# A reordered recurrence: ScalarE's copies, VectorE's next-head factors, and unused products in the last head

## The chip, the cores and the metric

The kernel is one program on one core of a Trainium2 chip. The metric is device time in microseconds (us) for one execution of the whole program. In the profile PE is TensorE's matmuls, PEld its weight loads, DVE is VectorE, ACT is ScalarE, POOL is GpSimd and SP is the engine that issues the weight transfers.

## The reference, cut to what matters

Two layers of a mixed block (state-space branch, convolution branch, differential attention) are followed by one hybrid layer, whose second half is the part changed here: eight heads of a gated recurrence over 512 positions, in both directions, with a state of 128 x 128.

```python
f = lb + (1 - lb) * sigmoid(f_logit)          # per head, both directions
S_t = diag(f_t) @ S_{t-1} + (1 - f_t) v_t^T   # o_t = S_t^T q_t
o_hg = rmsnorm(o_fw + o_bw, g_hg)
y_hg = o_hg * silu(hg)
h = h + rmsnorm(concat([y_att, y_hg]) @ w_out, g_post)
```

All matrices are fp32, x is 512 x 2048 and the input weights of the hybrid layer make 72 column blocks of 128.

## The kernel before, in words

A *unit* is one block of 128 output columns of a weight matrix: 16 row tiles k, and for each of them three products on 512 positions (the weight and the activation are each split in a rounded part and a remainder: `w_lo*h_hi`, `w_hi*h_lo`, `w_hi*h_hi`), 48 matmuls at L433. The weights of a unit arrive by SP, GpSimd splits them (L2584, L2586) in four pieces, and units alternate between two weight buffers and two PSUM banks, so that a unit's bank must be copied out (`evac`, L1025 on ScalarE) before the unit after next starts. Each engine's instructions stand in an order written out by hand; engines meet only by semaphores.

The recurrence is `recurrent()` in the functions of TensorE, ScalarE and VectorE. Head j (0 to 7) is computed while TensorE also runs the five units whose results head j+1 (and the output gate of j) need: `rec_after(j)` lists them, and a *quarter* is a quarter of a unit, 12 matmuls. For a head the positions are cut in four chunks of 128. Products between chunks are `far(j)` (L845). Inside a chunk the 128 x 128 matrix is built in eight *levels* of halves 64, 32, 16, 8, 4, 2, 1 and 0 (level 0 to 7). For level n:

- VectorE subtracts cumulated logarithms (`decays(j, n)`, L2423, issued one level ahead),
- ScalarE takes the exponentials (`decays(j, n)`, L1576),
- VectorE multiplies them into query and key factors, `rec_lq` (L2434) and `rec_lk` (L2436); level 7 has no decay and one addition (L2440),
- TensorE multiplies these: L858 for levels 0 and 1, L863 for levels 2 to 7.

VectorE's level n waits until TensorE has done level n-2, since the factors have two buffers. After level 7, TensorE runs eight quarters, then `combine(j)` (L870) and `far(j+1)`, two quarters and level 0 of the next head; in the last head, whose only unit is the gate, it is one quarter in place of two. In the meantime the gates of head j+1 are made: ScalarE's `rec_gates` is a sigmoid (L1423), VectorE's `rec_gates` turns it into the key factors `rec_kd` (L2268), ScalarE copies the query unit (`evac(u2)`, L1025), takes its tanh (L1430) and the logarithms (`rec_logs`, L1436, which wait for `rec_kd`), and VectorE then does the cumulated sums (`rec_sums`, L2284 and L2288), the rest, the diagonal blocks, the far factors, the normalisation of head j-1 (`finish`) and the first levels of head j+1. The names u0, u1 and u2 in ScalarE's order are the first three units of `rec_after(j)`.

Of the kernel before, what the change touches and what calls it, by code (L numbers as in the profile page):

```python
# [15 lines left out]
P = 128  # L16
# [399 lines left out]
def tensor_engine(nc, m, s):  # L416
# [406 lines left out]
    def recurrent():  # L823
        q = m.rec
        leave("rec")

        def values_in(j):
            t.wait_ge(*act.at("evac", UNIT["hv", 2, j]))
            if j:
                t.wait_ge(*act.at("oT", 3, j - 1))  # L830
            for c in range(NC):
                mm = t.transpose(bank[2][:, CS[c]], m.raw[3][:, CS[c]], m.ident)
            mm.then_inc(*pe.inc("vt", 3, j))

        def far(j):
            Q = lambda d, c: q.lq[d][:, CS[c]]
            K = lambda d, c: q.lk[d][:, CS[c]]
            q2 = q.small
            pairs = [(0, 1, 0, Q(0, 1)), (0, 2, 0, q2[:, 0, :]), (0, 3, 0, q2[:, 2, :]), (1, 2, 0, Q(0, 2)),
                     (1, 3, 0, q2[:, 1, :]), (2, 3, 0, Q(0, 3)), (1, 0, 1, Q(1, 0)), (2, 1, 1, Q(1, 1)),  # L840
                     (2, 0, 1, q2[:, 3, :]), (3, 2, 1, Q(1, 2)), (3, 1, 1, q2[:, 4, :]), (3, 0, 1, q2[:, 5, :])]
            t.wait_ge(*dve.at("fk", j))
            t.wait_ge(*act.at("q2", j))
            for src, dst, d, rhs in pairs:
                mm = t.matmul(bank[3 + src][:, CS[dst]], K(d, src), rhs, start=True, stop=True)  # L845
            mm.then_inc(*pe.inc("far", j))

        def level(j, n):
            h, b = HALVES[n], n % 2
            qq = q.lq[b] if h else q.qs  # L850
            t.wait_ge(*dve.at("lev", j, n))
            if n == 2:
                t.wait_ge(*act.at("vtok", 3, j))
            for c in range(NC):
                o = c * P
                if h >= 32:
                    for x in range(0, P, 2 * h):
                        mm = t.matmul(bank[3 + c][x:x + 2 * h, o + x:o + x + 2 * h], q.lk[b][:, o + x:o + x + 2 * h],  # L858
                                      qq[:, o + x:o + x + 2 * h], start=True, stop=True)
                else:  # L860
                    for x in range(0, P, 32):
                        at = (n - 2) % 3 * P + c * 32
                        mm = t.matmul(bank[2 if n < 5 else 7][x:x + 32, at:at + 32], q.lk[b][:, o + x:o + x + 32],  # L863
                                      qq[:, o + x:o + x + 32], start=True, stop=True)
            mm.then_inc(*pe.inc("level", j, n))

        def combine(j):
            t.wait_ge(*act.at("near", j))
            for c in range(NC):
                mm = t.matmul(bank[2][:, :], q.vtok[:, c, :], q.am[c], start=(c == 0), stop=(c == NC - 1))  # L870
            mm.then_inc(*pe.inc("o", 3, j))

        def finish(j):
            t.wait_ge(*act.at("osq", 3, j))
            t.matmul(bank[7][:, :], m.ones, q.th[0][:, :], start=True, stop=True).then_inc(*pe.inc("ms", "rec", j))

        def freeing(name, part):
            size = KT // 4
            if part == 0:
                begin(UNIT[name])  # L880
            mm = tiles(UNIT[name], part * size, part * size + size)
            mm.then_inc(*pe.inc("read", 2, part))

        for j in range(7):
            us = rec_after(j)
            if j == 0:
                quarters(us, 0, 4)
            far(j)
            quarters(us, *((4, 5) if j == 0 else (0, 2)))
            level(j, 0)  # L890
            values_in(j)
            if j:
                finish(j - 1)
                quarters(us, 2, 4)
            level(j, 1)
            quarters(us, *((5, 6) if j == 0 else (4, 6)))
            level(j, 2)
            quarters(us, 6, 8)
            level(j, 3)
            quarters(us, 8, 9)  # L900
            level(j, 4)
            quarters(us, 9, 11)
            level(j, 5)
            quarters(us, 11, 12)
            level(j, 6)
            level(j, 7)
            quarters(us, 12, 20)
            combine(j)
        gate, pair = ("hg", 2, 7), (("wo", 2, 0), ("wo", 2, 1))
        far(7)  # L910
        freeing(gate, 0)
        level(7, 0)
        values_in(7)
        finish(6)
        level(7, 1)
        freeing(gate, 1)
        level(7, 2)
        level(7, 3)
        freeing(gate, 2)
        level(7, 4)  # L920
        level(7, 5)
        unit(gate, 3, 4)
        level(7, 6)
        level(7, 7)
        behind(pair, ("out", 2), 0, 4)
        combine(7)
        behind(pair, ("out", 2), 4, 6)
        finish(7)
        behind(pair, ("out", 2), 6, KT)
# [82 lines left out]
def scalar_engine(nc, io, m, s):  # L1012
# [8 lines left out]
    def evac(name, dst):  # L1021
        u = UNIT[name]
        a.wait_ge(*s.unit.at(u))
        a.wait_ge(*act.now())
        a.activation(dst, bank[BANK[u]][:, :], ACT.Copy).then_inc(*act.inc("evac", u))  # L1025
# [493 lines left out]
    def recurrent():  # L1519
# [11 lines left out]
        def values_in(j):  # L1531
            a.wait_ge(*pe.at("vt", 3, j))
            a.wait_ge(*act.now())
            a.activation(q.vtok[:, :, :], chunks(bank[2][:, :]), ACT.Copy).then_inc(*act.inc("vtok", 3, j))
# [35 lines left out]
        def decays(j, n):  # L1570
            h, ex = HALVES[n], q.ex[n % 2]
            a.wait_ge(*dve.at("diff", j, n))
            for half, scale in ((0, -1.0), (1, 1.0)):
                at = ex[:, :, :].rearrange("p r (m x) -> p r m x", x=2 * h)[:, :, :, half * h:half * h + h]
                a.wait_ge(*act.now())
                a.activation(at, at, ACT.Exp, scale=scale).then_inc(*act.inc("decay", j, n))  # L1576
# [28 lines left out]
        for j in range(7):  # L1605
            u0, u1, u2, u3 = rec_after(j)[0:4]
            if j:
                output(j - 1)
            else:
                evac(u0, m.raw[0])  # L1610
            decays(j, 1)
            values_in(j)
            if j:
                evac(u0, m.raw[0])
            decays(j, 2)
            decays(j, 3)
            evac(u1, m.raw[1])
            decays(j, 4)
            decays(j, 5)
            decays(j, 6)  # L1620
            rec_gates(j + 1)
            evac(u2, m.raw[2])
            rec_query(j + 1)
            rec_logs(j + 1)
            if j:
                rstd_ln(j - 1)
                rstd_exp(j - 1)
            gather(j)
            far(j + 1)
            near(j)  # L1630
            far_small(j + 1)
            decays(j + 1, 0)
            evac(u3, m.raw[3])
            open_gate(j)
# [136 lines left out]
def vector_engine(nc, m, s):  # L1771
# [492 lines left out]
    def rec_gates(j):  # L2264
        v.wait_ge(*act.at("sigmoid", j))
        for d in range(2):
            v.wait_ge(*dve.now())
            v.tensor_scalar(m.rec.kd[j % 2][:, d, :], m.rec.gx[:, d, :], m.less_lb[:, d, j:j + 1], m.one_lb[:, d, j:j + 1],  # L2268
                            ALU.mult, ALU.add).then_inc(*dve.inc("kd", j))
# [11 lines left out]
    def rec_sums(j):  # L2281
        v.wait_ge(*act.at("logf", j))
        v.wait_ge(*dve.now())
        v.tensor_scalar(m.rec.gx[:, :, :], m.rec.gx[:, :, :], LOG_FLOOR, None, ALU.max).then_inc(*dve.inc())  # L2284
        for d in range(2):
            for c in range(NC):
                v.wait_ge(*dve.now())
                v.tensor_tensor_scan(m.rec.cum[:, d, c, 1:P + 1], m.ones, m.rec.gx[:, d, CS[c]], 0.0, ALU.mult,  # L2288
                                     ALU.add).then_inc(*dve.inc())
# [113 lines left out]
    def recurrent():  # L2403
# [70 lines left out]
        for j in range(7):  # L2474
            level(j, 0)
            level(j, 1)
            if j:
                mean(j - 1)
                if j > 1:
                    gate(j - 2)  # L2480
                open_gate(j - 1)
            level(j, 2)
            level(j, 3)
            level(j, 4)
            level(j, 5)
            rec_gates(j + 1)
            level(j, 6)
            level(j, 7)
            rec_sums(j + 1)
            rec_rest(j + 1)  # L2490
            blocks(j)
            rec_query(j + 1)
            far(j + 1)
            decays(j + 1, 0)
            if j:
                finish(j - 1)
# [270 lines left out]
```

## Time and profile before

| | |
|---|---|
| time before | 3124.18 us, median of 3 runs (3119.71 to 3124.83) |
| profiled execution | 3115.12 us, its span from first to last instruction 3113.5 us |
| TensorE busy (PE) | 2999.8 us, 96% of the span |
| VectorE, ScalarE, GpSimd busy | 57%, 32%, 64% |
| mean granted TensorE clock | 0.988 |
| chain that ended last | PE 76%, DVE 11%, ACT 5%, POOL 4% |
| transfers | 298.66 MB, mean 96 GB/s |

The profile is of one execution. A share of the span is a mean over stages: TensorE is busy nearly everywhere, and where it is not, the row of the first matmul after the gap names what it waited for. A granted clock of 1.00 is 2.4 GHz and one of 0.50 is 1.2 GHz; a value between is a mean over a stretch that has both.

### The profile page before, as it was taken

What the parts mean: (1) busy time and instruction counts of PE and PEld (TensorE: products, weight loads), DVE (VectorE), ACT (ScalarE), POOL (GpSimd) and SP (SyncE); (2) the same over time, 40 slices, a digit from 0 to 9 for tenths busy, and PEclk for the clock granted to TensorE, in tenths of its full rate; (3) what the DMA queues carried; (4) which work ended last, traced back from release to release, by engine and by line L of the source; (5) the groups of instructions that cost most, each with busy time, mean ns of one, the idle gap of its engine ahead of it and who ended that gap; (6) DMA issues with size and microseconds to landing.
All of it is one profiled execution on the core that took longest, in us unless ns stands there. A gap on an engine that the chain in (4) does not pass through costs nothing.

```text
span 3113.5 us, 39486 instructions
## 1 busy us (share of the span) xinstructions
PE 2999.8 (96%) x15184; PEld 2355.1 (76%) x15184; DVE 1760.7 (57%) x2350; ACT 1000.8 (32%) x1712; POOL 1986.1 (64%) x1860
## 2 busy tenths in 40 slices
PE   8999999999999999999999999999999999899997
PEld 5887777788778878777877777777777777687686
DVE  7645887751474569777217433335787778800512
ACT  6344123320134331334013232324444444411422
POOL 6666676576676656756767555556577776666374
PEclk9999999999999999999999999999999999999998
DMA  5322222233223322222422222222122212242222
GB/s 209 109 102 102 83 100 75 81 141 135 106 85 109 108 83 100 87 78 75 176 104 97 98 71 83 72 83 73 68 70 80 82 69 82 77 146 95 68 86 90
DMA packets 59339, 298.66 MB, mean 96 GB/s; under 512 B 6512, under 2 KB 7408, under 8 KB 29200
## 3 DMA queue, kind: packets, MB, share of 16 engines
q1 hardware_dynamic: 36960, 251.67, 23.0%
q10 hardware_dynamic: 22192, 44.48, 4.2%
q8 instruction: 120, 1.97, 0.3%
q14 instruction: 67, 0.55, 0.1%
HBM read 274.04 MB, written 16.84 MB: 93 GB/s over the span
## 4 chain that ended last, share of the span: by engine, by line
PE 76%; DVE 11%; ACT 5%; POOL 4%; issue 2%; DMA 1%; ACTq 1%; DVEq 0%; POOLq 0%
PE bank L433 66%; POOL w_lo L2586 3%; POOL w_hi L2584 1%; DVE rec_ex L2423 1%; PE bank L777 1%; DMA w_raw<-in_wall 1%; ACT att_sc L1313 1%; PE bank L786 1%; PE bank L794 1%; PE bank L870 1%; DVE rec_lk L2436 1%; DVE att_sc L2164 1%; ACT rec_ex L1576 1%; PE bank L957 1%; PE bank L845 1%
## 5 line engine op out<-in xcount | busy, mean ns | idle before, releaser
L433 PE MATMUL bank<-h_hi,w_lo 128*128 128x512 f32 x3712 | 1503.6, 405 | 25.3 <-POOL w_lo L2586 15.8
L433 PE MATMUL bank<-h_hi,w_hi 128*128 128x512 f32 x3712 | 1456.2, 392 | 0.0
L433 PE MATMUL bank<-h_lo,w_hi 128*128 128x512 f32 x3712 | 1453.7, 392 | 0.0
L2586 POOL TENSOR_TENSOR w_lo<-w_raw,w_hi 128x512 fp32r<-128x512 f32 x928 | 1304.3, 1405 | 77.4
L2584 POOL TENSOR_SCALAR w_hi<-w_raw 128x512 fp32r<-128x512 f32 x928 | 705.0, 760 | 1014.9 <-PE bank L433 926.9
L433 PEld LDWEIGHTS bank<-h_hi,w_lo 128*128 128x128 f32 x3712 | 702.4, 189 | 232.6 <-issue 49.4
L433 PEld LDWEIGHTS bank<-h_hi,w_hi 128*128 128x128 f32 x3712 | 701.1, 189 | 151.2
L433 PEld LDWEIGHTS bank<-h_lo,w_hi 128*128 128x128 f32 x3712 | 702.7, 189 | 147.1 <-issue 10.6
L1025 ACT ACTIVATE raw<-bank 128x512 f32<-128x512 f32 x148 | 88.6, 598 | 393.1 <-PE bank L433 354.1
L2089 DVE SCALAR_TENSOR_TENSOR bank<-cfm_up,par,bank 128x512 f32<-128x512 f32 x232 | 175.4, 756 | 8.3
L1796 DVE TENSOR_TENSOR sumsq<-sumsq,bank 128x512 f32<-128x512 f32 x80 | 55.0, 688 | 179.4 <-ACT bank L1709 145.2
L2250 DVE TENSOR_TENSOR xT<-bank,xT 128x512 f32<-128x512 f32 x32 | 22.1, 692 | 218.6 <-PE bank L433 218.1
L2423 DVE TENSOR_TENSOR rec_ex<-rec_cum 128x512 f32<-128x512 f32 x112 | 131.1, 1170 | 3.8
L1403 ACT ACTIVATE bank<-xT 128x512 f32<-128x512 f32 x32 | 19.3, 602 | 267.7 <-DVE xT L2250 267.7
L1576 ACT ACTIVATE rec_ex<-rec_ex 128x512 f32<-128x512 f32 x112 | 72.5, 647 | 73.2 <-DVE rec_ex L2423 68.9
L1483 ACT ACTIVATE band_sc<-band_sc,band_sm 128x512 f32<-128x512 f32 x64 | 46.3, 723 | 131.4 <-DVE band_sm L2376 130.4
L2434 DVE TENSOR_TENSOR rec_lq<-rec_ex,rec_qs 128x512 f32<-128x512 f32 x56 | 53.8, 961 | 54.2 <-ACT rec_ex L1576 45.1
L2373 DVE CUSTOM_DVE_ANT_0 band_sc<-bank,band_con 128x512 f32<-128x512 f32 x64 | 44.3, 692 | 62.9 <-PE bank L777 56.6
L1994 DVE TENSOR_TENSOR ssd_xdd<-bank,ssd_cur 128x512 f32<-128x512 f32 x16 | 11.1, 692 | 109.4 <-PE bank L535 109.4
L1836 DVE SCALAR_TENSOR_TENSOR h_lo<-xT,par,h_hi 128x512 fp32r<-128x512 f32 x48 | 53.8, 1122 | 30.1 <-ACT h_hi L1055 27.6
L1313 ACT ACTIVATE att_sc<-att_sc,att_sm 128x128 f32<-128x128 f32 (+3 forms) x64 | 36.1, 563 | 69.8 <-DVE att_sm L2167 68.2
L2401 DVE TENSOR_TENSOR xT<-bank,band_gz 128x512 f32<-128x512 f32 x8 | 5.5, 692 | 91.9 <-PE bank L794 91.8
(368 smaller groups left out, 2731.2 us busy)
## 6 DMA issues: line engine op xcount, KB each, us to landing
w_raw<-in_wall SPq DMA_DIRECT2D x230, 1024.0 KB, 4.9
x_scratch<-xT ACTq DMA_DIRECT2D x12, 1024.0 KB, 5.2
xT<-x_scratch ACTq DMA_DIRECT2D x12, 1024.0 KB, 8.9
ssd_abc<-acs_scratch ACTq DMA_DIRECT2D x16, 512.0 KB, 3.7
first_xin<-in_x SPq DMA_DIRECT2D x4, 1024.0 KB, 10.6
out<-last_z SPq DMA_DIRECT2D x4, 1024.0 KB, 4.1
w_raw<-in_wall SPq DMA_DIRECT2D x8, 256.0 KB, 9.8
att_tq<-att_uq ACTq DMA_DIRECT2D x32, 64.0 KB
```

The costliest lines, as they stand in the source:

```text
L433: mm = t.matmul(bank[BANK[u]][:, :], w[:, CS16[k]], h[:, k, :], start=(k == 0 and w is m.w_lo[b]), stop=(k == KT - 1 and w is m.w_hi[b] an ...
L1025: a.activation(dst, bank[BANK[u]][:, :], ACT.Copy).then_inc(*act.inc("evac", u))
L1313: a.activation(q.sc[b][c][:, 0:w], q.sc[b][c][:, 0:w], ACT.Exp, scale=0.125, bias=sm[:, 2 + c:3 + c], accum_out=sm[:, 4 + c:5 + c]).then_i ...
L1483: a.activation(sc[hh][:, :], sc[hh][:, :], ACT.Exp, scale=0.125, bias=sm[:, 2 + hh:3 + hh], accum_out=sm[:, 4 + hh:5 + hh]).then_inc(*act. ...
L1576: a.activation(at, at, ACT.Exp, scale=scale).then_inc(*act.inc("decay", j, n))
L1796: v.tensor_tensor(m.sumsq[:, :], m.sumsq[:, :], sq, ALU.add).then_inc(*dve.inc(*name))
L1836: v.scalar_tensor_tensor(m.h_lo[:, j, :], m.xT[:, j, :], gain(m, stage)[:, j:j + 1], m.h_hi[:, j, :].bitcast(F32), ALU.mult, ALU.subtract) ...
L2089: v.scalar_tensor_tensor(dst, q.up[:, k:k + T], w[:, k:k + 1], acc[:, :], ALU.mult, ALU.add).then_inc(*dve.inc("uc", l, c))
L2423: v.tensor_tensor(halves(ex[:, :, :], d, h, 1 - 2 * d), of, edge, ALU.subtract).then_inc(*dve.inc("diff", j, n))
L2434: v.tensor_tensor(q.lq[b][:, :], ex[:, 1, :], q.qs[:, :], ALU.mult).then_inc(*dve.inc())
L2584: g.tensor_scalar(m.w_hi[b][:, part], m.w_raw[b][:, part], 1.0, 1.0, ALU.mult, ALU.mult).then_inc(*s.hi.inc(u, n))
L2586: g.tensor_tensor(m.w_lo[b][:, part], m.w_raw[b][:, part], m.w_hi[b][:, part].bitcast(F32), ALU.subtract).then_inc(*s.lo.inc(u, n))
```

## The change

Three edits, all in the recurrence. On ScalarE the copies of u0 and u1 change places with one level's exponentials each. On VectorE the key factors of the next head move from before level 6 to behind level 7. On TensorE the last head gets 14 and 12 products of two constants, whose results nobody reads, into a bank that is free.

```diff
@@ tensor_engine, recurrent(), last head
+        def keep_running(n):
+            spare = bank[BANK[UNIT["hg", 2, 6]]]
+            t.wait_ge(*act.at("evac", UNIT["hg", 2, 6]))
+            for _ in range(n):
+                t.matmul(spare[:, 0:P], m.ident, m.ones, start=True, stop=True)
...
         level(7, 2)
+        keep_running(14)
         level(7, 3)
         freeing(gate, 2)
         level(7, 4)
+        keep_running(12)
         level(7, 5)
@@ scalar_engine, recurrent(), heads 0 to 6
             decays(j, 1)
             values_in(j)
+            decays(j, 2)
             if j:
                 evac(u0, m.raw[0])
-            decays(j, 2)
             decays(j, 3)
+            decays(j, 4)
             evac(u1, m.raw[1])
-            decays(j, 4)
             decays(j, 5)
             decays(j, 6)
             rec_gates(j + 1)
@@ vector_engine, recurrent(), heads 0 to 6
             level(j, 5)
-            rec_gates(j + 1)
             level(j, 6)
             level(j, 7)
+            rec_gates(j + 1)
             rec_sums(j + 1)
```

VectorE before, at the end of head 6's levels (`rec_lq` and `rec_lk` in pairs are levels 5 and 6, L2440 is level 7, `rec_kd_166` is head 7's key factor):

```order
L2423 TENSOR_TENSOR rec_ex_151<-rec_cum 128x256x2 x2
L2434 TENSOR_TENSOR rec_lq_157<-rec_ex_152,rec_qs 128x512
L2436 TENSOR_TENSOR rec_lk_159<-rec_ex_152,rec_kd_155 128x512
L2268 TENSOR_SCALAR rec_kd_166<-rec_gx,less_lb,one_lb 128x512 x2
L2434 TENSOR_TENSOR rec_lq_156<-rec_ex_151,rec_qs 128x512
L2436 TENSOR_TENSOR rec_lk_158<-rec_ex_151,rec_kd_155 128x512
L2440 TENSOR_TENSOR rec_lk_159<-rec_kd_155 128x512
L2284 TENSOR_SCALAR rec_gx<-rec_gx 128x1024
```

The same place in the changed kernel (its lines stand nine further down):

```order
L2432 TENSOR_TENSOR rec_ex_151<-rec_cum 128x256x2 x2
L2443 TENSOR_TENSOR rec_lq_157<-rec_ex_152,rec_qs 128x512
L2445 TENSOR_TENSOR rec_lk_159<-rec_ex_152,rec_kd_155 128x512
L2443 TENSOR_TENSOR rec_lq_156<-rec_ex_151,rec_qs 128x512
L2445 TENSOR_TENSOR rec_lk_158<-rec_ex_151,rec_kd_155 128x512
L2449 TENSOR_TENSOR rec_lk_159<-rec_kd_155 128x512
L2277 TENSOR_SCALAR rec_kd_166<-rec_gx,less_lb,one_lb 128x512 x2
L2293 TENSOR_SCALAR rec_gx<-rec_gx 128x1024
```

The two key factors, with their wait for ScalarE's sigmoid, went from ahead of level 6 to just ahead of the sums.

ScalarE before, in head 6, from the copy of the values on (`raw_61` is u0's copy, `raw_62` is u1's; the exponentials on `rec_ex` are levels 2 to 6 in order):

```order
L1534 ACTIVATE rec_vtok<-bank 128x512
L1025 ACTIVATE raw_61<-bank 128x512
L1576 ACTIVATE rec_ex_151<-rec_ex_151 128x32x16 x2
L1576 ACTIVATE rec_ex_152<-rec_ex_152 128x64x8 x2
L1025 ACTIVATE raw_62<-bank 128x512
L1576 ACTIVATE rec_ex_151<-rec_ex_151 128x128x4 x2
L1576 ACTIVATE rec_ex_152<-rec_ex_152 128x256x2 x2
L1576 ACTIVATE rec_ex_151<-rec_ex_151 128x512 x2
```

And in the changed kernel:

```order
L1543 ACTIVATE rec_vtok<-bank 128x512
L1585 ACTIVATE rec_ex_151<-rec_ex_151 128x32x16 x2
L1034 ACTIVATE raw_61<-bank 128x512
L1585 ACTIVATE rec_ex_152<-rec_ex_152 128x64x8 x2
L1585 ACTIVATE rec_ex_151<-rec_ex_151 128x128x4 x2
L1034 ACTIVATE raw_62<-bank 128x512
L1585 ACTIVATE rec_ex_152<-rec_ex_152 128x256x2 x2
L1585 ACTIVATE rec_ex_151<-rec_ex_151 128x512 x2
```

Each copy moved behind one level: u0's behind level 2's exponentials, u1's behind level 4's.

TensorE in the last head, between level 2 and level 3 (`rec_lq_156` and `rec_lq_157` are the two levels' factors, `con` holds the constants):

```order
 L433 MATMUL bank<-h_hi,w_hi_55 128x512
 L863 MATMUL bank<-rec_lq_156,rec_lk_158 32x32 x16
+L915 MATMUL bank<-con 128x128 x14
 L863 MATMUL bank<-rec_lq_157,rec_lk_159 32x32 x16
 L433 MATMUL bank<-h_hi,w_lo_57 128x512
```

The products stand ahead of level 3's, which wait for VectorE; twelve more stand in the same way between levels 4 and 5.

## Rows read from the trace of the kernel before

**Rows 1.** Stretches from one head's level 0 on TensorE to the next head's.
```profile
core 0: us, PE busy (x) PEld busy (x) DVE busy (x) ACT busy (x) POOL busy (x), PEclk, DMA share, GB/s
2244.14:2315.11 70.97, 68.87 (x495) 54.26 (x494) 55.17 (x55) 31.96 (x52) 49.79 (x40) 0.98 0.21 72
...
2526.53:2595.84 69.31, 67.28 (x495) 53.13 (x494) 55.53 (x58) 31.92 (x52) 48.81 (x40) 1.00 0.23 77
```

**Rows 2.** TensorE's waits in heads 0 to 6: total us, times, longest us.
```profile
PE bank L863 <- DVE rec_lk L2436: 10.1, 13, 1.0
PE bank L863 <- DVE rec_lk L2440: 4.0, 7, 0.6
```

**Rows 3.** TensorE's order of time, head 6: start, us, work, [idle before <-releaser].
```profile
2595.84 1.05 PE L858 MATMUL bank<-rec_lq,rec_lk 128*128 128x128 f32 x8
...
2619.87 0.46 PE L863 MATMUL bank<-rec_lq,rec_lk 128*32 128x32 f32 x32 [0.55 <-DVE rec_lk L2436]
2625.93 0.46 PE L863 MATMUL bank<-rec_lq,rec_lk 128*32 128x32 f32 x32
2630.30 0.46 PE L863 MATMUL bank<-rec_lq,rec_lk 128*32 128x32 f32 x32 [0.97 <-DVE rec_lk L2436]
```

**Rows 4.** VectorE's order of time in head 6, from level 0's factors on.
```profile
2593.89 1.67 DVE L2436 TENSOR_TENSOR rec_lk<-rec_ex,rec_kd 128x512 f32<-128x512 f32 x1
...
2605.76 0.69 DVE L2434 TENSOR_TENSOR rec_lq<-rec_ex,rec_qs 128x512 f32<-128x512 f32 x1 [3.43 <-ACT rec_ex L1576]
...
2618.11 0.69 DVE L2434 TENSOR_TENSOR rec_lq<-rec_ex,rec_qs 128x512 f32<-128x512 f32 x1 [2.77 <-ACT rec_ex L1576]
...
2627.43 1.13 DVE L2268 TENSOR_SCALAR rec_kd<-rec_gx,less_lb,one_lb 128x512 f32<-128x512 f32 x2 [1.60 <-ACT rec_gx L1423]
...
2630.35 0.92 DVE L2440 TENSOR_TENSOR rec_lk<-rec_kd 128x512 f32<-128x512 f32 x1
2633.79 1.15 DVE L2284 TENSOR_SCALAR rec_gx<-rec_gx 128x1024 f32<-128x1024 f32 x1 [2.52 <-ACT rec_gx L1436]
```

**Rows 5.** ScalarE's order of time in head 6.
```profile
2603.69 0.60 ACT L1025 ACTIVATE raw<-bank 128x512 f32<-128x512 f32 x1 [5.73 <-PE bank L433]
...
2629.37 0.60 ACT L1025 ACTIVATE raw<-bank 128x512 f32<-128x512 f32 x1 [1.98 <-PE bank L433]
...
2632.08 1.67 ACT L1436 ACTIVATE rec_gx<-rec_gx,lb,one_lb 128x512 f32<-128x512 f32 x2
```

**Rows 6.** VectorE from head 7's sums to its level 0.
```profile
2633.79:2664.86 31.07, 28.82 (x133) 22.66 (x131) 29.38 (x29) 16.92 (x31) 24.89 (x22) 1.00 0.19 68
```

**Rows 7.** VectorE's last factor for level 0 of heads 1 and 5.
```profile
2240.11 0.98 DVE L2436 TENSOR_TENSOR rec_lk<-rec_ex,rec_kd 128x512 f32<-128x512 f32 x1
...
2524.03 0.98 DVE L2436 TENSOR_TENSOR rec_lk<-rec_ex,rec_kd 128x512 f32<-128x512 f32 x1
```

**Rows 8.** TensorE's order of time in the last head.
```profile
2657.04 0.38 PE L845 MATMUL bank<-rec_lq,rec_lk 128*128 128x128 f32 x2
...
2659.63 0.48 PE L433 MATMUL bank<-h_hi,w_lo 128*128 128x512 f32 x1
...
2664.92 1.16 PE L858 MATMUL bank<-rec_lq,rec_lk 128*128 128x128 f32 x8 [2.30 <-DVE rec_lk L2436]
...
2677.10 0.66 PE L863 MATMUL bank<-rec_lq,rec_lk 128*32 128x32 f32 x32 [3.79 <-DVE rec_lk L2436]
...
2686.47 0.65 PE L863 MATMUL bank<-rec_lq,rec_lk 128*32 128x32 f32 x32 [2.91 <-DVE rec_lk L2436]
```

**Rows 9.** Stretches of the last head, from level 0 to level 7.
```profile
2662.50:2669.40 6.90, 4.05 (x19) 2.36 (x20) 6.59 (x7) 2.82 (x5) 4.34 (x4) 0.75 0.44 154
2669.40:2676.20 6.80, 3.91 (x60) 2.92 (x58) 6.29 (x8) 4.45 (x5) 2.67 (x2) 1.00 0.00 0
2676.20:2683.00 6.80, 5.90 (x44) 4.34 (x44) 6.32 (x10) 2.82 (x3) 0.00 (x0) 0.50 0.00 1
2683.00:2689.85 6.85, 3.94 (x72) 3.09 (x72) 6.31 (x7) 1.85 (x3) 2.52 (x2) 0.75 0.01 2
```

## The prediction

> **What bounds the kernel now.** I read the page first: TensorE is busy for 96% of the span, so only stages in which it waits, or runs at its lower clock, can give time. Then the recurrence, stretch by stretch from one head's level 0 to the next's [rows 1]. Heads 3 and 5 take 69.3 us at clock 1.00 (one of the two stands there). Heads 1, 2 and 4 take 71.0 us at 0.98 (one of the three stands there): in them TensorE fell to 1.2 GHz for a while behind levels 6 and 7, and that is the 1.7 us more. The waits of heads 0 to 6 add up to 10.1 + 4.0 us [rows 2]; in each head 0.55 before level 4 (six heads), 0.97 before level 6, and 4.0 / 7 = 0.57 before level 7, all for VectorE [rows 2, 3]. The last head has the long ones, 2.30, 3.79 and 2.91 us [rows 8], and 1.2 GHz in most of what follows them [rows 9].
>
> Why VectorE is late is read from its own waits. Before levels 2 and 4 it idles 3.43 and 2.77 us for ScalarE's exponentials, though it had delivered the differences earlier [rows 4]: ScalarE sat in front of a copy, 5.73 us, until TensorE had done the unit [rows 5]. Before level 6 it idles 1.60 us for ScalarE's sigmoid and spends 1.13 us on the next head's key factors [rows 4].
>
> **The copies.** With level 2's exponentials ahead of u0's copy and level 4's ahead of u1's, most of 3.43 and 2.77 us goes from VectorE's wait. Level 4 on TensorE misses its factors by 0.55 us, so that wait goes wholly: 6 x 0.55 = 3.3 us. The copies lose nothing: u0's waits for TensorE until 2603.69, long after the exponentials would be done, and the next user of the bank comes a unit later.
>
> **The next head's factors.** Level 6's two products move ahead by 1.60 + 1.13 us. TensorE's 0.97 goes, and level 7's 0.57 with it: its addition needs TensorE's level 5, which starts at 2625.93 [rows 3], and takes 0.92 us [rows 4], so it can be ready near 2628, while TensorE has a quarter to do until about 2629.3. That is 1.54 us per head for TensorE. What stands behind the moved factors is the logarithms: they start at 2632.08, after u2's copy (2629.37), a tanh and a table load [rows 5]. The factors would end about 1.1 us after the addition, near 2629, so some 3 us of cover are left, and the sums do not start later.
>
> But neither do they start earlier. They hang on u2's copy, which TensorE sets. From the sums to level 0's last factor VectorE is busy for 29.38 of 31.07 us [rows 6], with gaps only between instructions. So **what is late next is level 0 of the next head**. In head 6 that factor ends at 2593.89 + 1.67 = 2595.56, and TensorE uses it at 2595.84 [rows 3, 4]: 0.28 us in hand. Of the 1.54 us, a head without a clock fall keeps 0.28. In a head with one, TensorE comes later: head 5's factor is ready at 2524.03 + 0.98 = 2525.01 and used at 2526.53 [rows 1, 7], 1.52 us in hand, so the fall's 1.7 us is given back save for about 0.2. Head 1, whose chain has no earlier head to normalise, is ready at 2241.09 and used at 2244.14 [rows 1, 7]: the 1.54 us before it is kept whole. Head 7's level 0 waits 2.30 us already [rows 8], so nothing of head 6's 1.54 is kept. Sum: 1.54 + 3 x 1.52 + 2 x 0.28 = 6.7 us.
>
> **VectorE's chain itself** may become shorter. GpSimd splits weights as TensorE finishes units, and beside it VectorE's products take longer: the same kind of product took 1.67, 0.98 and 0.69 us [rows 4, 7]. TensorE comes to the end of a head about 1.5 us earlier against VectorE's chain, so GpSimd ends its splitting earlier and leaves VectorE alone in the last microseconds. Bounds from these rows: nothing, or 1.67 - 0.69 = 1.0 us for the last factor plus a little for the one ahead. I take 0.4, nearer to nothing because the same shift also brings GpSimd's start forward: 6 x 0.4 = 2.4 us.
>
> The Trainium skill (SBUF — State Buffer, "SBUF: two separate sides") has VectorE's two-input instructions and GpSimd take turns on one port pair, each held for a whole instruction. The durations above agree with that.
>
> **The unused products.** Twelve fp32 products of 128 columns and their issue take 2659.63 - 2657.04 = 2.59 us at full clock [rows 8], 0.216 us each. 14 take 3.0 us and 12 take 2.6 us, against waits of 3.79 and 2.91 us: at full clock they fit and delay nothing, and the stretch in which the 14 run had clock 1.00 [rows 9]. What they may give back is the 1.2 GHz behind: 6.8 us at 0.50 and 6.85 us at 0.75 [rows 9], 12 + 12 matmuls at L433 at about half speed. Most of that is no gain, because VectorE sets levels 4 and 5 there anyway (6.32 of 6.80 us busy). Only the quarter behind level 5 matters, since the output of the head follows it; a clock of 0.75 over 6.85 us is 3.4 us at half speed, which costs at most 1.7 us. Bounds 0 and 1.7 us; I take 0.8, since a rest of idle time stays behind each burst.
>
> **Sum.** 3.3 + 6.7 + 2.4 + 0.8 = 13.2 us. The profiled execution, 3115.1 us (span 3113.5 and 1.6 around it), would become 3101.9. It was 9 us faster than the median of the runs, 3124.2, and no row tells in which stage that lies; I take the same gain for both. Predicted median: 3124.2 - 13.2 = **3111.0 us**.
>
> **Rivals.**
>
> *Level 0 makes the clock fall instead.* The new wait before level 0 is 1.54 - 0.28 = 1.3 us where the clock did not fall and about 1.6 us where it did, less what the chain gains. 0.97 + 0.57 us with thin matmuls between them went with a fall in three heads of seven, and 2.30 us before head 7's level 0 with a clock of 0.75 around it [rows 9]. If each of heads 1 to 6 falls, that costs up to 6 x 1.7 = 10 us of the 13.2, about 3121 us. Against it: the new wait is one piece, with full-size matmuls on both sides. Chance 0.16.
>
> *The chain gains a full 1.3 us.* Then TensorE does not wait at level 0 at all, a head takes 69.3 - 0.55 - 1.54 = 67.2 us, and the five heads between levels 0 of heads 1 and 6 save 3 x 3.8 + 2 x 2.1 = 15.6 us; with head 0's 2.1, 0.6 to 1.3 of head 6 and up to 1.7 at the end about 20 us, 3104 us. The 1.67 us product speaks for it, and GpSimd's equal total work against it. Chance 0.13.
>
> *The three falls have another cause and stay.* Then 3 x 1.52 us fall away, and the gain is 8.6 us, 3115.6 us. The Trainium skill (TensorE: Matmul & The Clock Gate, "Why this matters for your kernels") asks only that gaps between bursts stay under about 3 us; by that rule the gaps of levels 6 and 7 could not lower the clock. The trace speaks against it: the falls come right behind them, and a fall follows the 2.30 us wait too. Chance 0.08.
>
> *The sums start later, and it is slower.* If ScalarE's sigmoid or the addition came late, the key factors, now behind level 7, would hold up the logarithms, and with them 31 us of VectorE and the next level 0, seven times. It decides once the factors end later than about 2632 in head 6's time; each microsecond past that costs 7 us, so 2.8 us past it turn 13.2 us of gain into a loss of 6.4, 3130.6 us. Against it are the 3 us of cover worked out above, and that VectorE reaches level 6 earlier. Chance 0.04.
>
> **How the numbers follow.** My forecast has 0.59; the rivals in their order 0.16, 0.13, 0.08 and 0.04. 0.2% of 3124 us is 6.2 us, and the runs of before lie 5.1 us apart, so that a smaller difference can hardly be told from no change. Faster: the forecast, the full chain gain, the other cause for the most part, and the milder half of the first rival: 0.82. Same: the rest of these, 0.13. Slower: 0.05. The forecast's own range is a gain of 8 to 18 us; to hold 8 in 10 it reaches to the chain's full gain plus the spread of a median, 3102, and toward the first rival, 3119.
>
> **What would show it.** Right, if: no L863 row names VectorE in heads 0 to 6; L858 rows of heads 2 to 7 carry waits near 1 us for `rec_lk`; VectorE's 3.43 and 2.77 us waits are mostly gone; the sums start as before after u2's copy; heads 1 to 5 take 68 to 68.7 us each at clock 1.00; the last head's stretch from level 3 to 7 is near 1.00 and about a microsecond shorter. Wrong, if heads stay at 69 us or more with clocks under 1.00 (level 0's wait lowers the clock), or if a head comes near 67 us (the chain shortened), or if the 14 products push level 3.

## The result, and the profile after

| | before | changed |
|---|---|---|
| median | 3124.51 us (4 runs, 3119.71 to 3126.65) | 3095.36 us (4 runs, 3094.91 to 3095.85) |
| profiled execution | 3115.12 us, span 3113.5 | 3095.04 us, span 3093.4 |
| mean granted clock | 0.988 | 0.992 |

The ratio of the runs is 0.9908, with a 95% interval of 0.9896 to 0.992; the medians lie 29 us apart. The profiled executions lie 20.1 us apart, and only these can be followed through the trace. Where the other 9 us lie is a question of the kernel before, and the first experiment takes it up. One later run of the kernel before had a mean clock of 0.847 and took 3362.33 us; it counts in no range and no ratio below, only in its session's median (3115.37 us, 3115.2 without it).

The 20.1 us by stages: level 0 of head 0 comes 2.8 us earlier (2176.59 against 2179.41; ahead of the recurrence the lower clock held for 20.5 us in this execution and for 27.3 us in that of before). From there to level 0 of head 7 it is 468.27 us against 485.51, **17.2 us less**. From that level 0 until the output's units run without a gap it is 39.67 against 41.24 us, 1.6 less, and 1.5 are lost behind it, where this execution has one fall of the clock, 267 us behind that level 0, that the other has not.

Heads 2, 5 and 6 of the changed kernel, level 0 to level 0, in the columns of [rows 1], and below them VectorE's stretch from head 6's sums to its level 0:

```profile
2306.42:2374.07 67.65, 67.26 (x495) 53.01 (x495) 55.83 (x58) 31.97 (x52) 47.64 (x40) 1.00 0.23 79
2509.33:2576.97 67.64, 67.25 (x495) 53.01 (x495) 55.82 (x58) 31.98 (x52) 47.65 (x40) 1.00 0.23 79
2576.97:2644.86 67.89, 64.53 (x483) 50.76 (x483) 56.08 (x58) 31.96 (x52) 49.15 (x42) 1.00 0.22 79
...
2546.77:2576.91 30.14, 29.81 (x137) 23.49 (x135) 28.45 (x29) 16.93 (x31) 23.42 (x20) 1.00 0.22 73
```

All heads from 1 on now take 67.5 to 67.9 us at clock 1.00, where [rows 1] had 69.3 to 71.0. The last line answers to [rows 6], one head earlier; before, the same stretch took 31.05 us:

```profile
2564.51:2595.56 31.05, 31.05 (x143) 24.84 (x143) 29.36 (x29) 16.93 (x31) 24.32 (x21) 1.00 0.20 68
```

TensorE's waits in the recurrence from 2180 us on, the last head included:

```profile
PE bank L858 <- DVE rec_lk L2445: 7.9, 7, 3.4
PE bank L863 <- DVE rec_lk L2445: 3.4, 3, 1.4
PE bank L433 <- DVE h_lo L1825: 1.0, 1, 1.0
```

and the same in TensorE's order of time, at head 6's level 0, the last head's level 0 and its levels 3, 4 and 5:

```profile
2576.97 1.16 PE L858 MATMUL bank<-rec_lq,rec_lk 128*128 128x128 f32 x8 [0.38 <-DVE rec_lk L2445]
...
2644.86 1.52 PE L858 MATMUL bank<-rec_lq,rec_lk 128*128 128x128 f32 x8 [3.36 <-DVE rec_lk L2445]
...
2656.75 0.46 PE L863 MATMUL bank<-rec_lq,rec_lk 128*32 128x32 f32 x32 [0.54 <-DVE rec_lk L2445]
...
2661.57 0.46 PE L863 MATMUL bank<-rec_lq,rec_lk 128*32 128x32 f32 x32 [1.41 <-DVE rec_lk L2445]
...
2666.33 0.46 PE L863 MATMUL bank<-rec_lq,rec_lk 128*32 128x32 f32 x32 [1.43 <-DVE rec_lk L2445]
```

The waits of [rows 2] are gone from heads 0 to 6; all three L863 waits left are the last head's. In their place heads 2 to 6 wait 0.38 us at level 0, and head 7's level 0 waits 3.36 us where [rows 8] had 2.30 (the rest of the 7.9 us is 2.65 before level 1 of head 0, as long as before the change). This closes the account of a head: one without a fall went from 69.36 to 67.64 us, which is 0.55 + 0.98 + 0.57 us of waits less 0.38; one with a fall gives 1.7 us more.

VectorE in head 6, from level 5 to the sums:

```profile
2599.44 1.22 DVE L2443 TENSOR_TENSOR rec_lq<-rec_ex,rec_qs 128x512 f32<-128x512 f32 x1 [1.05 <-ACT rec_ex L1585]
2600.69 0.98 DVE L2445 TENSOR_TENSOR rec_lk<-rec_ex,rec_kd 128x512 f32<-128x512 f32 x1
...
2607.08 1.13 DVE L2449 TENSOR_TENSOR rec_lk<-rec_kd 128x512 f32<-128x512 f32 x1 [2.53 <-PE bank L863]
2608.32 1.13 DVE L2277 TENSOR_SCALAR rec_kd<-rec_gx,less_lb,one_lb 128x512 f32<-128x512 f32 x2
2614.40 0.81 DVE L2293 TENSOR_SCALAR rec_gx<-rec_gx 128x1024 f32<-128x1024 f32 x1 [4.95 <-ACT rec_gx L1445]
```

Beside [rows 4]: the 3.43 and 2.77 us for exponentials are gone (1.05 us is left, at level 5), and VectorE now waits 2.53 us for TensorE before level 7, not TensorE for it. The key factors don't wait for the sigmoid, and end 4.95 us ahead of the sums; the sums still hang on ScalarE's logarithms.

The last head between levels 2 and 6, in the columns of [rows 9]:

```profile
2649.34:2656.14 6.80, 6.80 (x80) 5.79 (x76) 6.26 (x9) 4.45 (x5) 2.75 (x2) 1.00 0.00 0
2656.14:2662.94 6.80, 4.85 (x85) 3.86 (x85) 6.39 (x8) 3.11 (x3) 2.33 (x2) 1.00 0.01 4
2662.94:2669.79 6.85, 5.42 (x77) 4.43 (x78) 6.27 (x8) 1.50 (x3) 0.00 (x0) 1.00 0.00 0
```

It stays at 1.00, where [rows 9] had 0.50 and 0.75 for two of such stretches. Both bursts end ahead of the factors: behind them TensorE still waits 0.54 us at level 3 and 1.43 at level 5.

### The profile page after: what moved, and what is told of

Same layout as the page of the kernel before. It is cut to its first block, busy times and chain, and to the rows that moved or that the text cites. A ratio compares the mean times of both kernels' runs of the same rounds, so it can differ in the third digit from the quotient of the medians.

```text
span 3093.4 us, 39590 instructions
## 1 busy us (share of the span) xinstructions
PE 2997.9 (97%) x15236; PEld 2355.2 (76%) x15236; DVE 1750.6 (57%) x2350; ACT 1000.6 (32%) x1712; POOL 1976.8 (64%) x1860
## 4 chain that ended last, share of the span: by engine, by line
PE 74%; DVE 16%; ACT 4%; POOL 3%; issue 2%; DMA 1%; ACTq 1%; DVEq 0%; POOLq 0%
PE bank L433 65%; POOL w_lo L2595 2%; DVE rec_ex L2432 1%; DVE rec_cum L2297 1%; PE bank L777 1%; POOL w_hi L2593 1%; ACT att_sc L1322 1%; PE bank L786 1%; PE bank L794 1%; DMA w_raw<-in_wall 1%; DVE newton L1796 1%; DVE newton L1798 1%; DVE bank L1899 1%; DVE att_sc L2173 1%; PE bank L966 1%
## 5 line engine op out<-in xcount | busy, mean ns | idle before, releaser
L433 PEld LDWEIGHTS bank<-h_lo,w_hi 128*128 128x128 f32 x3712 | 701.7, 189 | 146.2 <-issue 10.5
L2432 DVE TENSOR_TENSOR rec_ex<-rec_cum 128x512 f32<-128x512 f32 x112 | 116.8, 1043 | 3.8
L2445 DVE TENSOR_TENSOR rec_lk<-rec_ex,rec_kd 128x512 f32<-128x512 f32 x56 | 58.9, 1052 | 1.9
```

The lines of the kernel that those rows point to most:

```text
L433: mm = t.matmul(bank[BANK[u]][:, :], w[:, CS16[k]], h[:, k, :], start=(k == 0 and w is m.w_lo[b]), stop=(k == KT - 1 and w is m.w_hi[b] an ...
L2432: v.tensor_tensor(halves(ex[:, :, :], d, h, 1 - 2 * d), of, edge, ALU.subtract).then_inc(*dve.inc("diff", j, n))
L2445: v.tensor_tensor(halves(q.lk[b][:, :], 0, h, 0), halves(ex[:, :, :], 0, h, 0), halves(kd[:, :, :], 0, h, 1), ALU.mult).then_inc(*dve.inc( ...
```

## The experiments

Each was timed in turn with the kernel before on one chip; "before" below is its median in the same session. 0.2% is about what such a comparison can tell from no change.

**The kernel before, once more.** No edit.

> The kernel before once more, unchanged. The gain in the medians (29 us) is 9 us more than the gain between the two profiled executions (20 us). Theory A: in its timed executions TensorE falls to 1.2 GHz more often than in the profiled one; then the runs differ in granted clock, about 0.988 at 3115 us and 0.985 or less at 3124 us, since a fall of 3.4 us lowers the mean by 0.0005 and costs 1.7 us. Theory B: the clock has nothing to do with it; then all runs show 0.988 and differ by something else, such as transfers.

3116.32 us beside 3115.72 for the same program, ratio 1.0001 (0.9992 to 1.0011); the runs lie between 3112.5 and 3123.4, so the first four runs of before lay at the upper end of what this kernel takes. The longest runs have the lowest mean clocks (0.987 at 3121.5 and 3123.4 us), as the first theory would have it; but at 0.988 alone the runs of the kernel before that were timed together here reach from 3114.6 to 3122.0 us, so that falls are not the only reason. The profiled run, 3121.53 us, shows another. Two of its heads, without a fall and with one, and TensorE's waits in heads 0 to 6:

```profile
2311.50:2381.99 70.49, 67.28 (x495) 53.16 (x494) 57.00 (x58) 31.96 (x52) 48.29 (x40) 1.00 0.22 76
2381.99:2454.08 72.09, 68.86 (x495) 54.30 (x494) 58.27 (x58) 31.92 (x52) 49.17 (x40) 0.98 0.22 74
```
```profile
PE bank L863 <- DVE rec_lk L2436: 17.6, 13, 1.7
```

Of heads 1 to 5 all but one are 1.1 us longer than their like in [rows 1], and level 4 waits 1.68 us in all of heads 0 to 6, not 0.55. How that comes, VectorE and GpSimd show at level 4 of head 5. This run:

```profile
2547.34 1.16 DVE L2434 TENSOR_TENSOR rec_lq<-rec_ex,rec_qs 128x512 f32<-128x512 f32 x1 [2.78 <-ACT rec_ex L1576]
2547.34 0.62 POOL L2584 TENSOR_SCALAR w_hi<-w_raw 128x512 fp32r<-128x512 f32 x1
...
2548.53 1.64 DVE L2436 TENSOR_TENSOR rec_lk<-rec_ex,rec_kd 128x512 f32<-128x512 f32 x1
```

The execution of before that the prediction read:

```profile
2548.80 0.69 DVE L2434 TENSOR_TENSOR rec_lq<-rec_ex,rec_qs 128x512 f32<-128x512 f32 x1 [2.77 <-ACT rec_ex L1576]
2548.80 1.16 POOL L2584 TENSOR_SCALAR w_hi<-w_raw 128x512 fp32r<-128x512 f32 x1
2549.52 0.98 DVE L2436 TENSOR_TENSOR rec_lk<-rec_ex,rec_kd 128x512 f32<-128x512 f32 x1
```

Both engines start in the same hundredth of a microsecond: by the record GpSimd's split follows 2 to 3 ns behind VectorE's product in all seven heads of the first trace, 10 ns in all seven of the second. One gets through in its short time (0.62 or 0.69 us), the other takes 1.16 us, and when VectorE is second its next product is longer too: 1.13 us by which level 4 is later, 7.9 us over seven heads. The Trainium skill (SBUF — State Buffer, "SBUF: two separate sides") says that whichever of the two starts first holds the shared ports for the whole instruction. The two traces agree in that one gets through and the other is held up. In the second the first to start wins; in the first GpSimd wins, though the record has it start 2 to 3 ns later, so that the order is not shown there. So the kernel before has two courses, and a near tie decides between them: from level 0 of head 0 to level 0 of head 7 it is 492.52 us here and was 485.51, 7.0 us that cover the 6.4 by which this run is longer. Its runs in all sessions reach from 3109.9 to 3129.4 us, and in one session, that of the last experiment, all nine lie above 3118 us. That the longer runs without a profile took the longer course is inferred, not seen.

**The copies alone.** Kernel before, with the ScalarE part of the change only.

```diff
+            decays(j, 2)
             if j:
                 evac(u0, m.raw[0])
-            decays(j, 2)
             decays(j, 3)
-            evac(u1, m.raw[1])
             decays(j, 4)
+            evac(u1, m.raw[1])
```

> ScalarE's two exchanges alone. My step in the prediction: they take only level 4's waits, 3.3 us and whatever falls go with them, so about 3121 us, and the waits before levels 6 and 7 stay. Rival: they do most of the work by themselves, because VectorE and then ScalarE's sigmoid come some 3 us earlier, so that the key factors are done in time for level 6; then the L863 waits of all three levels are gone and the median is 3095 to 3102 us.

3097.74 us beside 3115.72, ratio 0.9946 (0.9934 to 0.9958). One head, and all of TensorE's waits for VectorE from 2185 us, in head 0, to the end of head 6:

```profile
2375.60:2443.23 67.63, 67.29 (x494) 53.03 (x495) 55.81 (x58) 31.97 (x52) 46.86 (x40) 1.00 0.23 79
```
```profile
PE bank L858 <- DVE rec_lk L2436: 1.9, 5, 0.4
```

The heads are those of the changed kernel, and not only level 4's wait is gone but those of levels 6 and 7 as well, with the key factors where they were. VectorE, no longer held at level 4, delivers the differences of the later levels earlier, so ScalarE does levels 5 and 6 in one go behind the copy and ends the sigmoid 26.6 us behind level 0 (2537.49 - 2510.86), where before it was 31.5 us (2627.38 - 2595.84). VectorE then waits for the sigmoid with time to spare.

**The factors alone.**

```diff
-            rec_gates(j + 1)
             level(j, 6)
             level(j, 7)
+            rec_gates(j + 1)
```

> VectorE's move of the key factors alone. My step: the waits before levels 6 and 7 go, level 4's 0.55 us stay, and level 0 of the next head waits instead: 6.7 us and part of the 2.4, about 3116 us. Rival (the moved factors take the falls with them, which are more numerous in the median): 3100 to 3108 us, with heads at 68 to 69 us and clock 1.00.

3105.2 us, ratio 0.9967 (0.9954 to 0.998). Waits in the same stretch:

```profile
PE bank L863 <- DVE rec_lk L2436: 6.1, 7, 1.7
PE bank L858 <- DVE rec_lk L2436: 1.9, 5, 0.4
```

Levels 6 and 7 are free, level 4 waits 0.55 us in five of the heads 0 to 6 and 1.67 in two: the tie again, both ways in one execution. Most heads take 68.2 us, and the stretch from the sums to level 0 is 30.1 us here too.

**The products alone.** Kernel before with `keep_running(14)` and `keep_running(12)` in the last head.

> The 14 and 12 unused products of the last head alone. My step: 0.8 us, between 0 and 1.7, so 3123 to 3125 us, with clock near 1.00 from level 3 to level 7 of the last head. Rival: the bursts run at half clock and push levels 3 and 5, 1 to 5 us slower.

3113.35 us, ratio 0.9995 (0.9987 to 1.0004): not to be told from no change. From level 0 of the last head to the end it is 447.47 us, in [rows 8] 448.54; in five other profiles without products it was 450.7 to 452.1, in two more 448.05 and 448.77. Much of this is one more fall of the clock, about 269 us behind that level 0, which those five have and the other three have not; it costs 1.4 to 1.6 us. Ahead of it the products do show: level 7 of the last head ends 25.6 to 26.1 us behind its level 0 in all six profiles with them, and 26.7 to 29.2 us in all eight without.

**The change without the products, and the whole change again.**

```diff
-        keep_running(14)
         level(7, 3)
...
-        keep_running(12)
         level(7, 5)
```

> Both reorderings without the unused products. If the moved factors add something to the copies, heads 1 to 5 are shorter than the 67.6 us that the copies give alone; if the two edits take the same waits, the time is that of the copies alone, 3097.7 us within 1 us, and the products account for the rest, 1 to 3 us.

> The changed kernel once more, beside the same runs of before as the others. The 24 later runs of the kernel before have a median of 3115.7 us, the first four had 3124.5. Theory: the kernel before wanders between 3110 and 3126 us and the changed one does not, so 3095 us within 1 us again and a true gain of 20 to 21 us. Rival: both were slower or faster by session, so this one moves as before did, to 3087 us.

3097.53 us (ratio 0.9946, 0.9929 to 0.9962) without them and 3096.81 (0.9942, 0.9928 to 0.9957) with them, beside 3115.37. In the medians the products are worth 0.7 us, if anything: the runs overlap. In the traces they are worth 1.1 us, from level 0 of the last head to the end of its level 7, in the kernel without them and in the changed one:

```profile
2647.24:2673.91 26.67, 19.75 (x258) 14.69 (x258) 24.33 (x27) 11.55 (x14) 7.09 (x6) 0.74 0.09 37
2644.86:2670.43 25.57, 22.18 (x310) 17.57 (x310) 23.81 (x27) 11.52 (x14) 6.75 (x6) 0.93 0.10 38
```

In these two executions the fall 267 us behind level 0, which only the changed kernel's has, takes that back. Copies with factors take what copies alone took, 18 us: **the factors add nothing to the copies**. And beside the median of before here, 3115.37 us, the change gives 18.6 us, not 29.

**Products in the gaps of levels 6 and 7.** Kernel before; `fill(j, n)` issues n products of 128 x 128 of two constants, which nobody reads, in heads 0 to 6.

```diff
             quarters(us, 11, 12)
+            fill(j, 4)
             level(j, 6)
+            fill(j, 2)
             level(j, 7)
```

> The kernel before with four unused products ahead of level 6 and two ahead of level 7 in heads 0 to 6, in the order of before: only the clock can change, since no wait gets shorter. If the falls behind levels 6 and 7 are the gaps' doing, heads have clock 1.00 and the median loses two to four falls of 1.7 us, 3109 to 3113 us, and the waits of 0.97 and 0.57 us are replaced by products. If the falls have another cause, they stay in two to four heads and the time is 3114 to 3117 us.

3112.91 us beside 3115.37, ratio 0.9992 (0.9983 to 1.0002). Two of the heads:

```profile
2312.90:2382.28 69.38, 68.73 (x507) 54.69 (x506) 55.91 (x58) 31.98 (x52) 48.91 (x40) 1.00 0.22 77
2382.28:2451.64 69.36, 68.77 (x508) 54.58 (x506) 55.48 (x58) 31.95 (x52) 48.97 (x40) 1.00 0.22 77
```

With 0.97 + 0.57 us of waiting filled, all of heads 1 to 5 take 69.35 to 69.43 us at 1.00. So the falls of [rows 1] are those gaps' doing. The other profiles bear it out: the four that keep both waits have two to four falls each in heads 1 to 6 (one of them, in the second profile of before, stands behind level 4's 1.68 us), and the ten in which these waits are gone, filled or cut to 0.3 us have none. In the median it is no more than the comparison can tell.

**VectorE busier ahead of the sums.** The changed kernel, with three products whose results nobody reads.

```diff
             rec_gates(j + 1)
+            for _ in range(3):
+                v.wait_ge(*dve.now())
+                v.tensor_tensor(m.newton[:, :], q.qs[:, :], q.lk[0][:, :], ALU.mult).then_inc(*dve.inc())
             rec_sums(j + 1)
```

> The changed kernel with three unused VectorE products of 512 columns per head in the 5 us in which VectorE idles before the sums; nothing waits for them and their result is not read. Theory (VectorE's chain became shorter because GpSimd splits undisturbed while VectorE idles and is then ahead): GpSimd is slowed there, the sums overlap with its splitting again, the chain from the sums to level 0 grows from 30.1 us by 0.5 us or more and each of heads 1 to 6 with it, 3 us or more in all, 3098 us or more. Rival (the chain is shorter for what it waits for, not for GpSimd): no change, 3095 us.

3098.34 us, ratio 0.9947 (0.9932 to 0.9962), and the stretch stays at 30.2 us: this expectation failed. Seven microseconds into the stretch VectorE was 0.4 us late, and less than 0.1 of it was left at its end. The median is 1.5 us above the changed kernel's of the same session, but not for the recurrence, which takes 468.44 us in this profile and 468.27 in that one. Less work on VectorE ahead of the sums is thus not what made the stretch shorter; something paces it later.

**TensorE's units later.** The changed kernel, with seven products (1.5 us) behind level 7, whose results nobody reads: VectorE's levels are as early as in the changed kernel, but the next units, and GpSimd's splits that follow them, are as late as in the kernel before.

```diff
             level(j, 7)
+            t.wait_ge(*act.at("evac", UNIT[us[1]]))
+            for _ in range(7):
+                t.matmul(bank[BANK[UNIT[us[1]]]][:, 0:P], m.ident, m.ones, start=True, stop=True)
             quarters(us, 12, 20)
```

> The changed kernel with seven unused products (1.5 us) behind level 7 of heads 0 to 6, so that TensorE comes to the ends of its fourth and fifth unit, and GpSimd to its splits of the next weights, as late against VectorE's sums as in the kernel before. Theory (VectorE's chain from the sums to level 0 goes in step with GpSimd's splits, whose start TensorE sets): the chain grows from 30.1 us back to 31 us or more, and a head from 67.6 to 68.6 to 69 us. Rival (the chain is shorter for a reason of its own): it stays at 30.1 us, TensorE's level 0 loses its 0.4 us wait, and a head takes 67.6 + 1.5 - 0.4 = 68.7 us all the same; the chain tells the two apart, not the head.

3105.87 us, ratio 0.997 (0.9959 to 0.9981). A head, and head 6's stretch from the sums to level 0:

```profile
2381.42:2449.94 68.52, 68.52 (x509) 54.53 (x508) 56.22 (x58) 31.95 (x52) 47.62 (x40) 1.00 0.22 78
2555.81:2586.73 30.92, 30.92 (x143) 24.74 (x142) 29.23 (x29) 16.93 (x31) 23.31 (x20) 1.00 0.20 68
```

The stretch is back at 30.92 us, just under the 31 expected. What moved with it is where GpSimd's two last groups of splits start. In this kernel, 9.1 and 20.0 us into the stretch:

```profile
2564.89 0.62 POOL L2596 TENSOR_SCALAR w_hi<-w_raw 128x512 fp32r<-128x512 f32 x1 [5.07 <-PE bank L433]
...
2575.77 0.62 POOL L2596 TENSOR_SCALAR w_hi<-w_raw 128x512 fp32r<-128x512 f32 x1 [1.16 <-PE bank L433]
```

in the kernel before, 9.2 and 20.1 us into its stretch, which begins at 2564.51:

```profile
2573.72 0.62 POOL L2584 TENSOR_SCALAR w_hi<-w_raw 128x512 fp32r<-128x512 f32 x1 [4.18 <-PE bank L433]
...
2584.60 0.62 POOL L2584 TENSOR_SCALAR w_hi<-w_raw 128x512 fp32r<-128x512 f32 x1 [1.17 <-PE bank L433]
```

and in the changed kernel, 7.5 and 18.4 us into the one that begins at 2546.77:

```profile
2554.30 1.01 POOL L2593 TENSOR_SCALAR w_hi<-w_raw 128x512 fp32r<-128x512 f32 x1 [3.51 <-PE bank L433]
...
2565.18 0.65 POOL L2593 TENSOR_SCALAR w_hi<-w_raw 128x512 fp32r<-128x512 f32 x1 [1.10 <-PE bank L433]
```

The later the second of these starts in the stretch, the longer the stretch, though only by part of the delay: with the second group 18.4 us into it, it takes 30.14 us; with 20.0 and 20.1 us, 30.92 and 31.05; with 21.8 us (head 5 of the kernel before, behind a fall), 31.50. The kernel before has the short one too, with its own order on VectorE: in its second profile the second group starts 18.4 us into head 5's stretch, which takes

```profile
2494.75:2524.89 30.14, 29.82 (x137) 23.50 (x135) 28.45 (x29) 16.92 (x31) 23.40 (x20) 1.00 0.23 74
```

So VectorE's stretch depends on when GpSimd's splits fall in it, and their start is set by TensorE finishing a unit.

**One exchange alone.** Kernel before, only u1's copy behind level 4's exponentials; then only u0's behind level 2's.

```diff
-            evac(u1, m.raw[1])
             decays(j, 4)
+            evac(u1, m.raw[1])
```

> The second exchange alone: level 4's exponentials ahead of u1's copy, u0's copy where it was. If the wait before level 4 is all that has to go for the sigmoid to be early, level 6 has its factors in time and the time is that of both copies, 3097 to 3099 us. If the first exchange is needed too, waits before levels 4, 6 and 7 stay in part and the time lies between 3100 and 3112 us.

> The first exchange alone: level 2's exponentials ahead of u0's copy, u1's copy where it was. VectorE is 3 us earlier at level 2 but waits again for level 4's exponentials behind u1's copy, so the waits before levels 4, 6 and 7 stay and the time is 3113 to 3116 us. Rival: the earlier start carries through, and it is 3097 to 3105 us.

u1's: 3097.4 us, ratio 0.9946 (0.9932 to 0.9961). u0's: 3117.49 us, 1.0006 (0.9996 to 1.0015). One line of the diff thus holds nearly all. What is left in heads 1 to 6 with u1's exchange alone is a third of a microsecond before level 7:

```profile
PE bank L863 <- DVE rec_lk L2440: 2.0, 6, 0.3
```

With u0's alone VectorE merely waits later, 5.99 us in one piece at level 4, for exponentials that still stand behind u1's copy:

```profile
2618.05 0.69 DVE L2434 TENSOR_TENSOR rec_lq<-rec_ex,rec_qs 128x512 f32<-128x512 f32 x1 [5.99 <-ACT rec_ex L1576]
```

**A further step.** The changed kernel, with VectorE's normalisation of an earlier head moved out of the stretch ahead of level 0, to behind it.

```diff
             level(j, 0)
+            if j > 1:
+                finish(j - 2)
...
-            if j:
+            if j == 6:
                 finish(j - 1)
```

> The changed kernel with VectorE's normalisation of the head before (5 us) moved from ahead of level 0 to behind it, in heads 2 to 6; the last head keeps its old order. If VectorE's chain is what level 0 waits for, the 0.4 us waits of heads 2 to 6 go, heads take 67.2 us in place of 67.6, and it is 2 us faster than the changed kernel, about 3094 to 3095 us. Rival: ScalarE's square, which waits for that normalisation, now comes late for level 1's exponentials, level 1 waits on TensorE, and nothing is won or 2 to 5 us are lost.

3094.87 us beside 3121.45, ratio 0.9909 (0.9895 to 0.9922), where the change itself gave 0.9908: no clear gain over it. The stretch falls to 26.95 us and level 0 waits no more, but TensorE has a new wait, not at level 1, where the rival had it, but at the mean of an earlier head, which needs ScalarE's square:

```profile
PE bank L875 <- ACT rec_th L1600: 2.8, 5, 0.6
```

0.38 us at level 0 became 0.54 to 0.6 there, and heads take 67.7 to 67.8 us.

## Why the prediction was wrong

The direction and the list of stages were right; the time, 3111.0 us with 3102 to 3119, was not. Three steps failed; the second makes 9 of the 15.6 us by which the median was missed.

**"VectorE's chain itself" was mis-sized.** The prediction took 0.4 us a head, 2.4 in all, from bounds of 0 and 1.0. From the sums to the level-0 factor the stretches of heads 1 to 7 lost 1.4, 1.4, 1.4, 1.2, 1.4, 0.9 and 0.7 us, 8.3 in all. So level 0, which was indeed late next, waits 0.38 us in heads 2 to 6, where the prediction's numbers give 0.9 to 1.2 (1.3 and 1.6 less 0.4), and TensorE keeps most of what levels 4, 6 and 7 gave. Those stages gave 18.8 us in the profiles (17.2 and 1.6) where 13.2 were predicted. Of the 5.6 us between them 0.8 lie in the last head, and 0.55 in head 0: it too waits before level 4, at 2198.81, which [rows 2] leave out because they were read from 2200 us on, so that there are seven such waits and not six. The rest, some 4.3 us, is by subtraction this term. The reason given against more, that "the same shift also brings GpSimd's start forward", is the mechanism itself: the stretch follows the splits, and earlier splits end it earlier. The kernel with later units shows it, and the one with a busier VectorE shows that VectorE's own work ahead of the sums matters by less than 0.1 us. The rival "the chain gains a full 1.3 us", with about 20 us, came nearest: 0.7 to 1.4 us a head, and 18.8 us in those stages, though level 0 still waits and a head takes 67.6 us, not 67.2.

**"I take the same gain for both".** It was carried to a median 9 us above the profiled execution, and the change removed that excess along with the rest. In the one long run that was profiled (3121.53 us) the excess is a wait that the change takes away; that the first four runs were long for the same reason is not shown. Before, level 4 missed its factors, so every microsecond by which a tie delayed them was paid; now level 4's last factor ends at 2596.10 and TensorE uses it at 2600.49, 4.4 us later. The changed kernel's eight runs span 3.1 us, those of before 19.5. Where before had a median of 3115.37 us the gain was 18.6.

**"The copies" and "The next head's factors" were shared out wrongly.** 3.3 and 6.7 us were predicted for them; alone they give 18.0 and 10.5, together no more than 18. The prediction held the waits of levels 6 and 7 to be the factors' doing, since VectorE waited for the sigmoid there. It did not ask why the sigmoid was late: ScalarE did it behind the exponentials of level 6, which waited for VectorE's differences, which waited at level 4.

Right were: the waits of levels 4, 6 and 7 go; level 0 is late next from head 2 on; the sums come no earlier and no later against u2's copy; the falls in heads 1, 2 and 4 were the gaps' doing and don't return behind level 0, so that the first and the third rival fell; the factors end 4.95 us ahead of the sums, where the fourth rival had them late; the products delay no level. The third rival's rule (the Trainium skill, TensorE: Matmul & The Clock Gate, "Why this matters for your kernels") is not enough here: falls stood behind waits of 0.97 and 0.57 us, and went when these were filled. The 0.8 us for the products lie between the 0.7 of the medians, which can't be told from none, and the 1.1 of the traces.

## What to carry to other kernels

When an engine waits for another, follow that one back to what held it until the chain leaves the stage: here one copy, in front of one level's exponentials, was behind all three late levels, and a row's named releaser was only the last link. Before adding a profiled gain to a median, look whether the spread of the runs lies in a wait that the change removes. And where the instructions of two engines hold each other up, the length of a stretch on one depends on when the other begins (30.14 to 31.5 us here); bounds by the shortest and the longest instruction don't say which comes.

## What was unexpected of the hardware

A VectorE product and a GpSimd split that start 2 to 10 ns apart, at 2547.34 in one execution and 2548.80 in the other, went either way in executions of the same program, and kept the side for all seven heads (level 4's wait 0.55 or 1.68 us in each); with the factors moved alone both sides came in one execution. And 0.4 us of delay put into VectorE's stretch vanished in it, as 1.5 us of delay for TensorE's units made it 0.8 us longer: VectorE's speed there was largely a matter of GpSimd's timing.
